# An encoder with routed experts on one core: row transfers without drains, single-row fetches, and a first pair picked by one-hot products

### Which function is being tuned?

```python
h = rms_norm(x, ln_ffn[l])
# router: top-1 group of 4, then top-2 of its 8 experts
_, grp = lax.top_k(g_logits, 1)
top_v, top_i = lax.top_k(e_in, TOP_K)
gate = grp_w * jax.nn.softmax(top_v, axis=-1)
expert = grp * EPG + top_i
...
def expert_block(args):
    xblk, e = args                      # gathered token rows, 1024 wide
    a = xblk @ w_gate[e]                # 1024 x 256
    u = xblk @ w_up[e]                  # 1024 x 256
    return (jax.nn.silu(a) * u) @ w_down[e]   # 256 x 1024
...
out = zeros.at[st].add(yb[dest] * sw[:, None])   # back to the token's row
x = x + out
```

### What was edited?

GpSimd no longer drains after clearing a buffer; it waits for a semaphore that the memset raises. Rows are fetched back one transfer at a time, in eight steps at pairs 4 to 11, and each is added at the end of the following pair on VectorE. The first pair's rows are no longer gathered: VectorE marks them as one-hot columns, and TensorE multiplies `htok` by these, which yields the rows already transposed. Since `htok` is now read later, the weights of expert 4, which overwrite it, are loaded only after these products. Warming products on TensorE are cut, counts are computed before ranks, and the transposes of the next pair's second half move ahead of the hidden transposes in the pairs without a combine.

```diff
@@ SyncE
                 sp.wait_ge(rows_out, (l + 1) * (16 * C))
+                sp.nop(nofuse=True)
+                sp.wait_ge(xs_ps, sp.snap(passes_before) * (2 * PAIRS) + 2)
                 sp.nop(nofuse=True)
                 load_gate_up(4, 4, ROUTING_ROW)
@@ GpSimd, gather(r)
-                        if r >= 2:
+                        if r >= 3:
                             pool.wait_ge(xs_ps, seen * (2 * PAIRS) + (2 * r - 2))
                             pool.nop(nofuse=True)
-                            pool.memset(xrows[:, r % 2, :], 0.0)
-                            pool.drain()
+                            pool.memset(xrows[:, r % 2, :], 0.0).then_inc(rows_zero, 1)
+                            pool.wait_ge(rows_zero, seen * (PAIRS - 3) + (r - 2))
+                            pool.nop(nofuse=True)
@@ GpSimd, fetch_back
-                        else:
-                            pool.wait_ge(back_done, seen * C + c)
+                        if j >= 2:
+                            pool.wait_ge(back_done, seen * (2 * C) + (j - 1))
                             pool.nop(nofuse=True)
-                            for k in range(2):
-                                pool.memset(back[:, k, :], 0.0)
-                            pool.drain()
-                        for k in range(2):
-                            pool.indirect_dma_start(out=back[:, k, :], ...)
+                            pool.memset(back[:, k, :], 0.0).then_inc(back_zero, 1)
+                            pool.wait_ge(back_zero, seen * (2 * C - 2) + (j - 1))
+                            pool.nop(nofuse=True)
+                        pool.indirect_dma_start(out=back[:, k, :], ...)
-                    for r in range(3):
+                    for r in range(1, 3):
                         gather(r)
                     for r in range(PAIRS):
                         if r + 3 < PAIRS:
                             gather(r + 3)
                         if r < NS:
                             send(r)
-                        if NS <= r < NS + C:
-                            fetch_back(r - NS)
+                        for j in range(2 * C):
+                            if FETCH_AT[j] == r:      # 4, 5, ..., 11
+                                fetch_back(j)
@@ VectorE
+                step(dve.scalar_tensor_tensor(out=first_key, in0=both[:, :, 0:2], scalar=-1000.0, in1=rk[:, :, 0:2], op0=ALU.mult, op1=ALU.add))
+                step(dve.tensor_scalar(first_key, first_key, 1000.0, None, ALU.add))
+                mark_first()      # first_slots = (iota == first_key), 128 x 512
...
-                        if NS < r <= NS + C:
-                            c = r - NS - 1
-                            dve.drain()
-                            for k in range(2):
-                                dve.wait_ge(back_in[k], seen * (16 * C) + 16 * (c + 1))
-                                step(dve.tensor_tensor(x[:, c, :], x[:, c, :], back[:, k, :], ALU.add))
-                            dve.drain().then_inc(back_done, 1)
...                         # after the y_parts of pair r:
+                        for j in range(2 * C):
+                            if FETCH_AT[j] == r - 1:
+                                c, k = j // 2, j % 2
+                                dve.drain()
+                                dve.wait_ge(back_in[k], seen * (16 * C) + 16 * (c + 1))
+                                dve.tensor_tensor(x[:, c, :], x[:, c, :], back[:, k, :], ALU.add).then_inc(back_done, 1)
+                                dve.drain()
@@ TensorE
+                def first_rows(u):
+                    for k in range(4):
+                        for c in range(C):
+                            m = mm(bank[u][:, k * P:(k + 1) * P], htok[:, c, 4 * u + k, :], first_slots[:, c, :], c == 0, c == C - 1)
+                    m.then_inc(xs_ps, 1)
...
+                    first_rows(0)
                     for k in range(2):
                         for c in range(C):
                             ...   # table of row numbers
                     m.then_inc(table_ps, 1)
-                    warm(WARM[2], 256)
-                    for u in range(2):
-                        row_transposes(seen, 0, u)
+                    first_rows(1)
@@ TensorE, pair r
                         if i >= G0:
                             combine(seen, i, units[0:2])
+                        elif r < PAIRS - 1:
+                            row_transposes(seen, r + 1, 1)
                         hidden_transposes(seen, r)
-                        if r < PAIRS - 1:
-                            row_transposes(seen, r + 1, 1)
                         if i >= G0:
+                            if r < PAIRS - 1:
+                                row_transposes(seen, r + 1, 1)
                             combine(seen, i, units[2:4])
```

More of the change, by code:

```diff
@@ L280, in encoder_kernel @@
         silu = silu_.rearrange("p (n f) -> p n f", n=2)
+        first_slots = silu_.rearrange("p (c s) -> p c s", c=C)
         hid = hid_.rearrange("p (n f) -> p n f", n=2)
@@ L304, in encoder_kernel @@
         elsewhere = stat(172, 4)
+        first_key = stat(184, 8).rearrange("p (c b) -> p c b", c=C)
         gain_k = [stat(192, KD), stat(304, KD)]
@@ L361, in encoder_kernel @@
         back_ready, back_done = sem("back_ready"), sem("back_done")
+        rows_zero, back_zero = sem("rows_zero"), sem("back_zero")
+        first_ready, htok_in, htok_whole = sem("first_ready"), sem("htok_in"), sem("htok_whole")
         gate_up_in = [sem(f"gate_up_in{i}") for i in range(6)]
@@ L380, in encoder_kernel @@
         N_PARAM = 8
-        WARM = (3, 2, 9)
+        WARM = (3, 1)
         ROUTING_ROW = 4096
@@ L384, in encoder_kernel @@
         UNITS = 8 * (GROUPS - G0)
+        FETCH_AT = [NS + j if NS + 2 * C < PAIRS else NS + j // 2 * 2 for j in range(2 * C)]
         LATE = PAIRS - NS
@@ L431, in _ @@
             load_x(0)
+            sp.sem_inc(htok_whole, L)
+            sp.sem_inc(htok_in, 16 * L)
             passes_before = sp.alloc_register("sp_passes")
@@ L583, in _ @@
                         sp.nop(nofuse=True)
-                        gate_up_of(2)
+                        load_gate_up(5, 5)
+                        sp.dma_start(htok_flat, token_rows.rearrange("(c p) n -> p c n", p=P)).then_inc(htok_in, 16)
+                        sp.wait_ge(htok_in, again * 16 + (L - l) * 16)
+                        sp.nop(nofuse=True)
+                        sp.sem_inc(htok_whole, 1)
+                        sp.wait_ge(xs_ps, again * (2 * PAIRS) + 2)
+                        sp.nop(nofuse=True)
+                        load_gate_up(4, 4)
             for c in range(C):
@@ L731, in send, with fetch_back @@
                                                 bounds_check=2 * T - 1, oob_is_err=False).then_inc(rows_sent[r % 2], 16)
-                    def fetch_back(c):
-                        if c == 0:
+                    def fetch_back(j):
+                        c, k = j // 2, j % 2
+                        if j == 0:
                             for b in range(2):
@@ L740, in fetch_back @@
                             pool.nop(nofuse=True)
-                        else:
-                            pool.wait_ge(back_done, seen * C + c)
+                        if j >= 2:
+                            pool.wait_ge(back_done, seen * (2 * C) + (j - 1))
                             pool.nop(nofuse=True)
-                            for k in range(2):
-                                pool.memset(back[:, k, :], 0.0)
-                            pool.drain()
-                        for k in range(2):
-                            pool.indirect_dma_start(out=back[:, k, :], out_offset=None, in_=choice_rows,
-                                                    in_offset=bass.IndirectOffsetOnAxis(ap=idx_back[:, k, c:c + 1], axis=0),
-                                                    bounds_check=2 * T - 1, oob_is_err=False).then_inc(back_in[k], 16)
-                    for r in range(3):
+                            pool.memset(back[:, k, :], 0.0).then_inc(back_zero, 1)
+                            pool.wait_ge(back_zero, seen * (2 * C - 2) + (j - 1))
+                            pool.nop(nofuse=True)
+                        pool.indirect_dma_start(out=back[:, k, :], out_offset=None, in_=choice_rows,
+                                                in_offset=bass.IndirectOffsetOnAxis(ap=idx_back[:, k, c:c + 1], axis=0),
+                                                bounds_check=2 * T - 1, oob_is_err=False).then_inc(back_in[k], 16)
+                    for r in range(1, 3):
                         gather(r)
@@ L758, in _ @@
                             send(r)
-                        if NS <= r < NS + C:
-                            fetch_back(r - NS)
-                    pool.wait_ge(back_done, seen * C + C)
+                        for j in range(2 * C):
+                            if FETCH_AT[j] == r:
+                                fetch_back(j)
```

(35 more changed lines are left out.)

### Where does the old version spend its time?

One profiled execution on the slowest core, in us unless ns is written; L12 is line 12 of the kernel. 1 busy time (PEld: TensorE's weight loads), 2 busy tenths in 40 slices (PEclk: granted clock), 3 DMA queues, 4 the chain that ended last, 5 costly groups with the idle time before them and its releaser, 6 DMA issues.

```text
span 1330.5 us, 15828 instructions
## 1 busy us (share of the span) xinstructions
PE 1218.3 (92%) x5794; PEld 809.1 (61%) x5794; DVE 535.5 (40%) x906; ACT 418.1 (31%) x878; POOL 301.9 (23%) x344
## 2 busy tenths in 40 slices
PE   6999999999969958799999999999999899678996
PEld 5977778888843323444588677788887433344443
DVE  3356443434341122533464655334335211244435
ACT  4436742222322211112251577322124222111223
POOL 4564620000022122211332765000001222122110
PEclk9999999999989989899999999999999899888998
DMA  9501063336278997889821101333463799977981
GB/s 291 179 6 43 1 237 96 95 95 267 112 291 350 416 426 314 341 340 411 290 61 67 48 1 48 111 96 95 142 253 127 299 418 425 403 296 294 405 359 64
DMA packets 108255, 286.52 MB, mean 215 GB/s; under 512 B 14605, under 2 KB 76557, under 8 KB 92753
## 3 DMA queue, kind: packets, MB, share of 16 engines
q1 hardware_dynamic: 97024, 262.15, 52.0%
q0 software_dynamic: 9856, 18.62, 3.9%
q10 hardware_dynamic: 1296, 4.72, 0.9%
HBM read 291.06 MB, written 16.79 MB: 231 GB/s over the span
## 4 chain that ended last, share of the span: by engine, by line
PE 70%; issue 12%; DVE 5%; DMA 4%; POOLq 2%; POOL 2%; ACT 2%; DVEq 1%; ACTq 1%; SPq 0%
PE bank L1400 65%; PE bank L1547 2%; PE bank L1679 2%; DMA arena<-w_gate_up 1%; DMA arena<-token_rows,idx 1%; DMA arena<-choice_rows,idx_back 1%; POOLq L715 1%; POOLq L746 1%; DMA ring<-w_in 1%; PE bank L1609 1%; DVE small L1168 1%; PE bank L1735 1%; ACTq L920 1%; DVE w_chunk_low L1037 1%; ACT arena L913 0%
## 5 line engine op out<-in xcount | busy, mean ns | idle before, releaser
L1400 PE MATMUL bank<-arena 128*64 128x512 f32 (+4 forms) x1378 | 292.4, 517 | 5.6 <-ACT arena L878 2.4
L1400 PEld LDWEIGHTS bank<-arena 128*64 128x64 f32 (+2 forms) x1378 | 128.6, 149 | 147.5 <-issue 128.2
L1400 PE MATMUL bank<-ring,arena 128*64 128x512 f32 (+1 forms) x736 | 175.0, 605 | 3.8 <-DMA ring<-w_gate_up 3.3
L1400 PE MATMUL bank<-y_parts,chosen 128*128 128x512 f32 x384 | 110.0, 436 | 28.3 <-DVE y_parts L1384 28.3
L1400 PEld LDWEIGHTS bank<-ring,arena 128*64 128x64 f32 (+1 forms) x736 | 56.1, 142 | 108.5 <-issue 107.1
L1400 PEld LDWEIGHTS bank<-y_parts,chosen 128*128 128x128 f32 x384 | 76.6, 209 | 47.9 <-DVE y_parts L1384 21.1
L1400 PE MATMUL bank<-hT_gate_low,w_chunk_high 128*128 128x512 f32 x256 | 101.8, 398 | 1.5 <-issue 1.2
L1400 PE MATMUL bank<-hT_gate_high,w_chunk_low 128*128 128x512 f32 x256 | 101.2, 395 | 0.0
L1400 PE MATMUL bank<-hT_gate_high,w_chunk_high 128*128 128x512 f32 x256 | 101.2, 395 | 0.0
L1342 DVE TENSOR_TENSOR arena<-arena,bank 128x256 f32<-128x256 f32 x32 | 13.4, 418 | 188.0 <-ACT arena L972 188.0
L1307 DVE TENSOR_TENSOR x<-x,bank 128x512 f32<-128x512 f32 x96 | 65.3, 686 | 37.7 <-PE bank L1400 37.1
(11 more groups left out here) (241 smaller groups left out, 2172.4 us busy)
## 6 DMA issues: line engine op xcount, KB each, us to landing
arena<-w_gate_up SPq DMA_DIRECT2D x36, 2048.0 KB, 13.4
ring<-w_gate_up SPq DMA_DIRECT2D x28, 2048.0 KB, 13.3
ring<-w_down SPq DMA_DIRECT2D x32, 1024.0 KB, 10.0
arena<-w_down SPq DMA_DIRECT2D x32, 1024.0 KB, 12.0
ring<-w_in SPq DMA_DIRECT2D x34, 512.0 KB, 6.1
arena<-w_out SPq DMA_DIRECT2D x8, 1024.0 KB, 6.2
ring<-w_in SPq DMA_DIRECT2D x4, 1024.0 KB, 12.9
ring<-w_oa SPq DMA_DIRECT2D x16, 256.0 KB, 2.8
```

Of the source, the lines that this page charges most:

```text
L1400: return pe.matmul(out, lhsT, rhs, start=first, stop=last)
```

### How long did it take before?

| what | before |
|---|---|
| time, median of 3 (lowest, highest) | 1330.55 us (1325.86, 1333.55) |
| the profiled execution, its own time and its span | 1332.31 us, 1330.5 us |
| TensorE busy | 1218.3 us (92%) |
| VectorE, ScalarE, GpSimd busy | 535.5, 418.1, 301.9 us |
| mean DMA throughput | 215 GB/s |
| VectorE idle ahead of the additions of fetched rows (L1364) | 107.2 us, 106.9 us of it ended by the fetch's DMA |
| GpSimd idle between the clearing memset at 475.65 us and its gather at 492.22 us | 15.61 us |
| GpSimd idle ahead of the next three fetches (L748) | 8.73, 7.38, 8.54 us |

### What was predicted before the run?

TensorE was taken to set the expert part's pace, with the weight stream close behind. Waits 45, clock 10 and first pair 10 made 65 us; less a third for the stream, 45 us gained gave 1285 us, range 1264 to 1308 us.

### What happened to the run time?

New time over old: 0.9567, so faster.

| what | before | after |
|---|---|---|
| median time (lowest, highest) | 1329.18 us (1325.86, 1333.55), 4 runs | 1271.57 us (1271.06, 1273.20), 4 runs |
| ratio to before, 95% interval | | 0.9567 [0.9536, 0.9598] |
| span of the profiled execution | 1330.5 us | 1270.2 us |
| TensorE busy | 1218.3 us | 1207.5 us |
| TensorE not busy (span less busy) | 112.2 us | 62.7 us |

The kernel became 57.6 us faster. (The four runs of the kernel before are the three in the table of before and one more.) The predicted 1285 us lay 13.4 us too high, and the range of 1264 to 1308 us holds the result.

The account below looks back on a forecast made before the run.

Parts of the forecast that it names:

- TensorE stands behind VectorE, which stands before the fetched rows, and this goes away: Middle pairs: TensorE's 53 us of waits for y_parts and hidden values go almost wholly, 45 us counted as removable.
- a rest for the first fetch: Middle pairs: the first fetch still waits for the sends, so only 45 of 53 us count as removable.
- The two reasons given for it: Middle pairs: GpSimd no longer stands 7 to 16 us behind transfers, and fetched rows are wanted after the next pair's y_parts.
- The clock comes back, 10 us: TensorE around the stalls: clock returns from 0.90 to 0.93 to near 1, perhaps 5 us a layer.
- The first pair starts earlier, 5 us in a layer, 10 us in both: Start of a layer's experts: short products replace gathered rows and transposes, 5 us off a layer, 10 us in both.
- an estimate of 8 us: First pair: 64 short matrix instructions at 0.13 us are 8 us, half of them running ahead of the table.
- A third of 65 us is taken back by the weight stream: Expert part: some removed TensorE idle time becomes waiting for weights; a third of 65 us returns, leaving 45 us gained.
- The whole sum: Whole kernel: 45 + 10 + 10 = 65 us for TensorE alone, a third taken back, 45 us gained, 1285 us.
- The forecast of the other side: Both layers: the stream already binds, all removed idle returns as waits for weights, late load adds 5 us: 1335 us.

### Why was the prediction right, and where its sizes were off?

**The main cause.** Of the 57.6 us, 52 come from taking the drains away between GpSimd's memsets and its transfers: with this alone the kernel took 1279.0 us beside 1331.0 us. A drain stood until the transfer that GpSimd had in flight had landed: in the new kernel with the drain ahead of gathers put back, a gather started at 504.0 us, where the fetch in flight had been issued at 491.7 us and landed at 503.1 us. There was one drain ahead of the gather and one ahead of the fetches of a pair. Two landings one after the other made the pair some 21.5 us long, where it takes 16 us without them. With both drains put back into the new kernel it took 1309.8 us; with either of them alone 1271.2 and 1272.8 us, the time of the new kernel within the noise.

**TensorE stands behind VectorE, which stands before the fetched rows, and this goes away.** Right: TensorE's waits for y_parts and for the hidden values were 28.3 + 24.9 = 53 us, and none of them is left. Too small as a size: 45 us were counted, with a rest for the first fetch, which must wait for the sends. No rest showed.

**The two reasons given for it.** The prediction named two: no stands on GpSimd, and a fetched row that is wanted only after the y_parts of the next pair. Only the first is needed. With the additions at their old place the new kernel took 1272.5 us, and single fetches with late additions, added to the drains' removal, left the time at 1279.7 beside 1279.0 us. They help only while the drains stand: with both drains put back the new kernel was still 21 us faster than the kernel before, and its earlier first pair explains only about 7 us of that.

**The clock comes back, 10 us.** Right in kind, too small in size. The granted clock was 0.90 to 0.93 in the stretches with stalls and is 1.00 there now, the upper of the two levels, 2.4 GHz. Ahead of one of its falls TensorE had stood idle for 11.2 us, and from 490 to 495 us the granted clock was 0.50. The same 384 combining products took 110.0 us and take 99.2 us, and they are not all that gained: TensorE was busy at the lower level for 45.2 us before and for 12.9 us now, which by an estimate from these two numbers is worth 16 us. The Trainium skill ("TensorE: Matmul & The Clock Gate", section "What's actually happening") says that the clock goes to 1.2 GHz when the engine is idle and that activity releases it; the trace agrees, with 0.50 at the end of the idle time and 1.00 in the stretches without stalls.

**The first pair starts earlier, 5 us in a layer, 10 us in both.** Right in kind, a little too large: the first gate/up product came 3.6 and 4.3 us earlier in the two layers, and with the first pair gathered again the kernel was about 7 us slower (1279.7 us). The products took 5.23 + 3.82 us in layer 0, where the granted clock was 0.50 until 384.8 us, and 3.83 + 3.82 us in layer 1, against an estimate of 8 us. One number of the working was misread: from the end of the table at 382.34 us to the gate/up products at 394.97 us it is 12.6 us, and not 8.6. What the later load of expert 4 costs by itself was not tried.

**A third of 65 us is taken back by the weight stream.** This is the term of the sum that was furthest off. The stream did take something back, as the waits for weights grew from 3.8 to 14.5 us, but that is 10.7 us and not 20 (a third of 65 us would be 21.7; the sum used 20). The prediction took about a third because the DMA share was 1.00 in one stretch of layer 1. But a full share there didn't mean that the stream could not follow: in the same stretch, from 1085 to 1155 us, the new kernel moves 422 GB/s, hardly more than the 418 of before, and TensorE idles 4.05 us where it idled 12.5. The room elsewhere was also misjudged: 361 and 316 GB/s over 82 us each leave, against 418 GB/s, 11 us in layer 0 and 20 us in layer 1, and not 20 us in each. The limit is near all the same: the middle stretches now run at 422 to 423 GB/s and a share of 1.01, and a pair of 16.1 us at 422 GB/s is 6.8 MB, of which 6.3 MB are its weights. So the new kernel works close to where the stream would set the pace. That it would go no faster with yet less waiting was not tried.

The Trainium skill ("DMA: Bandwidth & Descriptors", section "Where 436 GB/s comes from") puts the ceiling of the paths into on-chip memory at 435 GB/s and the limit of one core at device memory at about 358 GB/s, and says that the second binds for transfers between the two. Here, with one core at work, the trace shows 423 GB/s over 82 us, near the first figure and above the second, so the measurement decides against the second as a bound.

**The whole sum.** The prediction's 45 + 10 + 10 less 20 us came to 45 us. In the same terms the traces show 53 us for the waits behind VectorE, about 16 us for the clock and 8 us for the first pair, less 10.7 us for weights and 6.4 us for waits for ScalarE's copy, which the prediction did not have. That makes some 60 us, as far as the terms can be kept apart. The two spans, 1330.5 and 1270.2 us, differ by 60.3 us, of which 112.2 - 62.7 = 49.5 us is less time in which TensorE isn't busy and 10.8 us is less busy time. The predicted time came out 13.4 us too high because the stalls, the clock and the stream were all sized to the careful side.

**The forecast of the other side**, that the stream binds both layers already and all idle time returns as waits for weights, did not come: 10.7 us of 66 returned.

### What carries over to other kernels?

When an engine that issues transfers also clears their buffers, let a semaphore on the memset release the transfer and not a drain, which stood here until the earlier transfer had landed. When judging such stands, add up what the issuing engine needs for one turn of the loop and set it beside the turn of the pacing engine: one stand of 6 to 11 us in a turn of 16 us cost nothing that could be measured here, and two cost 38 us in all, although each fetch had more lead than before. Count the lead of a transfer only after that sum is below the turn.

### What was not expected of the hardware?

- A drain on GpSimd after a memset of 0.95 us took as long as the indirect transfer in flight: 10.03 us of idle time between memset and gather where the fetch had been issued a microsecond ahead of the memset, against 0.81 us with a semaphore in its place. That fetch landed 11.2 us after its issue, 0.8 us before the gather started.
- VectorE's waits are poorly tied to the time. With the drains alone away it still waited 45.3 us for fetched rows at 16 additions, up to 5.9 us each, while TensorE waited 4.0 us for the hidden values and not at all for y_parts; with all in place VectorE waited for none of them, and the middle pairs still came 16.0 us apart in both kernels (by the memsets ahead of the gathers of layer 0, on average over five pairs).
- The DMA engines held 422 and 423 GB/s through stretches of 70 and 82 us in the new kernel, and 424 GB/s through one of 82 us (1155 to 1237 us) with the drains alone away, with indirect transfers of rows among the weights.
